# Eight-slot expert rings: VectorE's side steps placed half a round later, and its two v sums on slots 0 and 4

### Which function is being tuned?

```python
def peer_ffn(xn, w_pq, sub_keys, u_tab, v_tab):      # 256 tokens, D = 1024
    q = jnp.einsum('td,de->te', xt, w_pq).reshape(T, 8, 2, 128)
    s = jnp.einsum('thcd,hcnd->thcn', q, sub_keys)   # scores against 128 keys
    s_top, i_top = lax.top_k(s, 16)
    cand = s_top[:, :, 0, :, None] + s_top[:, :, 1, None, :]
    best, pos = lax.top_k(cand.reshape(T, 8, 256), 16)
    ids = ...                                        # 8 * 16 = 128 expert rows of each token
    gates = jax.nn.softmax(best, axis=-1)
    a = jax.nn.gelu(einsum('cd,chkd->chk', xc, u_tab[ids]), approximate=False)
    return einsum('chk,chkd->cd', gates * a, v_tab[ids])

def reference(...):
    h = x
    for layer in range(2):                           # 0: gated linear attention, 1: FoX attention
        hn = rmsnorm(h, norm_mix[layer])
        if layer == 1:
            k, v, c = shared_kv(h, kv_norm, kv_w, fox_b_f)
        h = h + (gla_mixer(hn, ...) if layer == 0 else fox_mixer(hn, ..., k, v, c))
        h = h + peer_ffn(rmsnorm(h, norm_ffn[layer]), ...)
    return rmsnorm(h, norm_final)
```

### What does the change do?

It sets the two `v` slots of a round that VectorE adds up to 0 and 4 (they were 2 and 3). VectorE adds one at the end of each half round, where it added both after its fifth dot. ScalarE waits for them half by half. In the programs of VectorE and ScalarE the side steps stand one half round later against the expert halves, in some places only partly; the order in which the PSUM pairs are taken and the place of the products of the first layer on TensorE are made to fit.

```diff
--- before.py
+++ after.py
@@ -32,7 +32,7 @@
 TWO = 2
 TWOS = RING // TWO
 ROUNDS = SLOTS // RING
-VEC_SLOTS = [2, 3]
+VEC_SLOTS = [0, 4]
 PE_SLOTS = [j for j in range(RING) if j not in VEC_SLOTS]
 VEC = len(VEC_SLOTS)
 QUARTER = ROUNDS // 4
@@ -186,18 +186,23 @@
     out.append((("r", 1), 2))
 
     turn(("route", 0, 0, 1), ("k", 1), ("route", 0, 0, 2), among=(0, 1))
-    turn("kdec", "state", ("q", 1), *[("level", 1, i) for i in range(LEVELS)], among=(0, 1))
-    turn(("o", 1), ("route", 0, 0, 3), ("T", "o0", 1), ("wo", 0, 1), ("T", "ffn0", 1), ("route", 0, 1, 0), ("route", 0, 1, 1),
+    turn("kdec", "state", ("q", 1), *[("level", 1, i) for i in range(6)], among=(0, 1))
+
+    level6 = 1 - out[-1][1]
+    out += [(("route", 0, 0, 3), 1 - level6), (("level", 1, 6), level6), (("level", 1, 7), level6), (("o", 1), level6)]
+    turn(("T", "o0", 1), ("wo", 0, 1), ("T", "ffn0", 1), ("route", 0, 1, 0), ("route", 0, 1, 1),
          among=(0, 1))
     for b in range(TILES):
         before = (0, 1) if b == 0 else (1, 0)
-        out += [(("T", "kv", b), 1), (("fl", b), 0), (("K", b), 1),
-                (("route", *before, 2), 0), (("V", b), 1), (("route", *before, 3), 0), (("Q", b), 1)]
+
+        x, y = out[-2][1], out[-1][1]
+        out += [(("T", "kv", b), x), (("fl", b), y), (("K", b), x),
+                (("route", *before, 2), y), (("V", b), x), (("route", *before, 3), y), (("Q", b), x)]
         if b == 0:
-            out += [(("keys", 1, 0), 0), (("keys", 1, 1), 0)]
-        out += [(("att", b, 0), 0), (("att", b, 1), 1), (("T", "o1", b), 0), (("wo", 1, b), 1),
-                (("gain", "ffn1", b), 0), (("T", "ffn1", b), 1), (("route", 1, b, 0), 0),
-                (("route", 1, b, 1), 1)]
+            out += [(("keys", 1, 0), y), (("keys", 1, 1), y)]
+        out += [(("att", b, 0), y), (("att", b, 1), x), (("T", "o1", b), y), (("wo", 1, b), x),
+                (("gain", "ffn1", b), y), (("T", "ffn1", b), x), (("route", 1, b, 0), y),
+                (("route", 1, b, 1), x)]
     turn(*[("route", 1, 1, j) for j in range(2, 4)], ("gain", "final", 0), ("gain", "final", 1), among=(0, 1))
     return out
 
@@ -843,16 +848,13 @@
                     nc.vector.scalar_tensor_tensor(
                         out=u_ring[:, j, :], in0=u_ring[:, j, :], scalar=1.0, in1=near,
                         op0=ALU.mult, op1=ALU.mult, accum_out=dots[:, j:j + 1]).then_inc(u_free, 1)
-                    if j != SUB:
-                        continue
-
-                    dve.wait_ge(gelu_ready, r * TWOS + TWOS // 2)
-                    for k, jv in enumerate(VEC_SLOTS):
-                        dve.wait_ge(v_loaded[jv], r * 16 + 16)
-                        dve.wait_ge(vec_free, r * VEC + (VEC + k))
-                        nc.vector.scalar_tensor_tensor(
-                            out=h[:, b, :], in0=v_ring[:, jv, :], scalar=weights_s[:, jv:jv + 1],
-                            in1=h[:, b, :], op0=ALU.mult, op1=ALU.add).then_inc(vec_free, 1)
+                jv = VEC_SLOTS[q]
+                dve.wait_ge(gelu_ready, r * TWOS + (jv // TWO + 1))
+                dve.wait_ge(v_loaded[jv], r * 16 + 16)
+                dve.wait_ge(vec_free, r * VEC + (VEC + q))
+                nc.vector.scalar_tensor_tensor(
+                    out=h[:, b, :], in0=v_ring[:, jv, :], scalar=weights_s[:, jv:jv + 1],
+                    in1=h[:, b, :], op0=ALU.mult, op1=ALU.add).then_inc(vec_free, 1)
 
             def experts(ph, first, last):
                 in_halves(dve, half, ph, first, last)
...
                 before = PHASES[ph]
                 bring_near(ph)
-                choose_pairs(*before, 1, [0])
                 experts(ph, 0, 1)
                 experts_end(ph - 1)
+                experts(ph, 1, 2)
+                first_fox(b)
+                choose_keys(*before, 1, [0])
+                experts(ph, 2, 3)
+                choose_keys(*before, 1, [1])
+                choose_pairs(*before, 1, [0])
+                experts(ph, 3, 4)
                 choose_pairs(*before, 1, [1])
                 gate_inputs(*before, 1)
-                experts(ph, 1, 2)
-                first_fox(b)
                 number(*before, 1, [0])
-                experts(ph, 2, 3)
+                experts(ph, 4, 5)
                 number(*before, 1, [1])
+                forget_gate(b)
+                experts(ph, 5, 6)
                 weigh(*before, 1)
-                experts(ph, 3, 5)
-                forget_gate(b)
-                experts(ph, 5, 7)
+                experts(ph, 6, 8)
                 choose_keys(*before, 2, [0])
-                experts(ph, 7, 8)
+                experts(ph, 8, 9)
                 choose_keys(*before, 2, [1])
                 choose_pairs(*before, 2, [0])
-                experts(ph, 8, 9)
+                experts(ph, 9, 10)
                 choose_pairs(*before, 2, [1])
                 gate_inputs(*before, 2)
...
                 number(*before, 3, [1])
-                weigh(*before, 3)
+
                 attention(b, ATT_AT[b][12])
                 for at in range(13, 20):
-                    experts(ph, at, at + 1)
+                    experts(ph, at + 1, at + 2)
                     attention(b, ATT_AT[b][at])
-                experts(ph, 20, 23)
+                    if at == 13:
+                        weigh(*before, 3)
+                experts(ph, 21, 24)
...
@@ -1219,8 +1226,7 @@
             def half(ph, r, q):
 
                 layer, b = PHASES[ph]
-                if q == 0:
-                    act.wait_ge(vec_free, r * VEC + VEC)
+                act.wait_ge(vec_free, r * VEC + (q + 1))
                 for t in range(q * SUB // TWO, (q + 1) * SUB // TWO):
                     slots = range(t * TWO, (t + 1) * TWO)
                     s = slice(t * TWO, (t + 1) * TWO)
...
@@ -1789,14 +1797,15 @@
             queries_gla(1, "q1", [1])
             experts(0, 8, 9)
             for i in range(LEVELS):
+                level(1, i)
                 experts(0, 9 + i, 10 + i)
-                level(1, i)
+                if i == 5:
+                    queries(0, 0, 3)
+                elif i == 6:
+                    scores(0, 0, 3)
             experts(0, 17, 18)
             gla_heads(1)
-            experts(0, 18, 19)
-            queries(0, 0, 3)
-            experts(0, 19, 20)
-            scores(0, 0, 3)
+            experts(0, 18, 20)
             transpose_rows(("o0", 1), rows)
             experts(0, 20, 21)
             pe.wait_ge(*freed(("T", "o0", 1)))
```

More of the change, by code:

```diff
@@ L974, in _ @@
             weigh(0, 0, 1)
-            experts(0, 4, 6)
+            experts(0, 4, 7)
             choose_keys(0, 0, 2)
-            experts(0, 6, 7)
+            experts(0, 7, 8)
             choose_pairs(0, 0, 2)
             gate_inputs(0, 0, 2)
-            experts(0, 7, 8)
+            experts(0, 8, 9)
             number(0, 0, 2)
             weigh(0, 0, 2)
-            experts(0, 8, 9)
             level_begin(1)
@@ L991, in _ @@
             nc.vector.tensor_tensor(qf, qf, qkT[:, 1, 0, :, :], ALU.mult).then_inc(z_ready, 1)
-            experts(0, 18, 20)
-            gla_out(1)
             choose_keys(0, 0, 3)
-            experts(0, 20, 21)
+            experts(0, 18, 19)
             choose_pairs(0, 0, 3)
             gate_inputs(0, 0, 3)
-            experts(0, 21, 22)
+            experts(0, 19, 20)
+            gla_out(1)
             number(0, 0, 3)
+            experts(0, 20, 21)
             weigh(0, 0, 3)
-            experts(0, 22, 23)
+            experts(0, 21, 24)
             residual(0, 1)
-            experts(0, 23, 24)
+            experts(0, 24, 25)
             norm(("ffn0", 1), xn[:, 1, :], NORMS.index(("ffn0", 1)))
-            experts(0, 24, 27)
+            experts(0, 25, 27)
             choose_keys(0, 1, 0)
@@ L1012, in _ @@
             weigh(0, 1, 0)
[L1013 to L1017, removed]
+            experts(0, 29, HALVES)
             for ph, b in ((1, 0), (2, 1)):
@@ L1044, in _ @@
                 number(*before, 2, [0])
-                experts(ph, 9, 10)
+                experts(ph, 10, 11)
                 number(*before, 2, [1])
+                choose_keys(*before, 3, [0])
+                experts(ph, 11, 12)
                 weigh(*before, 2)
-                choose_keys(*before, 3, [0])
-                experts(ph, 10, 11)
                 choose_keys(*before, 3, [1])
                 choose_pairs(*before, 3, [0])
-                experts(ph, 11, 12)
+                experts(ph, 12, 13)
                 choose_pairs(*before, 3, [1])
@@ L1055, in _ @@
                 number(*before, 3, [0])
-                experts(ph, 12, 13)
+                experts(ph, 13, 14)
                 number(*before, 3, [1])
-                weigh(*before, 3)
                 attention(b, ATT_AT[b][12])
                 for at in range(13, 20):
-                    experts(ph, at, at + 1)
+                    experts(ph, at + 1, at + 2)
                     attention(b, ATT_AT[b][at])
```

(83 more changed lines are left out.)

### What did one profiled run look like?

The page is one execution under the profiler, slowest core; times in us unless marked ns, Lnnn a source line. Parts: engine busy times, 40 slices in busy tenths (PEclk is TensorE's granted clock), DMA queues, the critical chain, the costliest instruction groups (busy, mean ns, idle before and its releaser), DMA issues.

```text
span 1783.0 us, 16092 instructions
## 1 busy us (share of the span) xinstructions
PE 1295.1 (73%) x4541; PEld 723.5 (41%) x4568; DVE 1110.6 (62%) x2405; ACT 555.5 (31%) x1526; POOL 1017.3 (57%) x1061
## 2 busy tenths in 40 slices
PE   9987874777874787877865588979877377656563
PEld 6555442343532545543352264635444144222221
DVE  4356775738588647656466757855459669755555
ACT  3312243423132412453222331355323212322222
POOL 2026666655566454565655645565656665666664
PEclk9999887888887999878997799988989788887787
DMA  9349999998999799998998979998998998999997
GB/s 356 107 162 359 371 364 380 354 367 329 407 405 366 285 363 353 409 371 322 402 393 311 353 297 419 419 380 330 361 418 346 354 356 292 366 390 344 369 375 285
DMA packets 186335, 623.58 MB, mean 350 GB/s; under 512 B 25600, under 2 KB 25600, under 8 KB 186256
## 3 DMA queue, kind: packets, MB, share of 16 engines
q0 software_dynamic: 147456, 536.94, 78.6%
q1 hardware_dynamic: 38800, 85.71, 12.9%
HBM read 621.53 MB, written 1.05 MB: 349 GB/s over the span
## 4 chain that ended last, share of the span: by engine, by line
PE 38%; DVE 18%; issue 15%; another core or an unknown queue 12%; DMA 7%; POOL 4%; ACT 4%; ACTq 0%; SPq 0%; DVEq 0%; POOLq 0%; PEldq 0%
PE acc L1655 19%; DVE u_ring L843 8%; PE pair L1508 5%; PE pair L1580 5%; PE pair L1495 5%; DMA u_ring<-in_peer_u,ids 3%; POOL v_ring L555 2%; DVE h L853 2%; POOL u_ring L541 2%; DMA wbuf<-in_fox_w_q 1%; ACT L1228 1%; DVE scratch L706 1%; ACT diag L1239 1%; DMA wbuf<-in_peer_w_q 1%
## 5 line engine op out<-in xcount | busy, mean ns | idle before, releaser
L1655 PE MATMUL acc<-v_ring,diag 128*128 128x512 f32 x1524 | 791.0, 675 | 348.2 <-ACT diag L1239 186.7
L555 POOL DMA_INDIRECT v_ring<-in_peer_v,ids x512 | 509.2, 995 | 479.4 <-PE acc L1655 281.8
L843 DVE SCALAR_TENSOR_TENSOR u_ring<-u_ring,pair 128x1024 f32<-128x1024 f32 x508 | 598.8, 1217 | 192.6 <-DMA u_ring<-in_peer_u,ids 156.9
L541 POOL DMA_INDIRECT u_ring<-in_peer_u,ids x512 | 495.0, 967 | 269.0 <-issue 245.5
L1655 PEld LDWEIGHTS acc<-v_ring,diag 128*128 128x128 f32 x1524 | 322.3, 219 | 763.9 <-issue 689.9
L1228 ACT ACTIVATE gelus<-dots 128x2 f32<-128x2 f32 x256 | 51.2, 200 | 549.2 <-DVE u_ring L843 355.1
L853 DVE SCALAR_TENSOR_TENSOR h<-v_ring,weights_s,h 128x1024 f32<-128x1024 f32 x128 | 164.3, 1284 | 34.9 <-ACT weights_s L1231 20.0
L1580 PE MATMUL pair<-xT,wbuf 128*128 128x128 f32 x896 | 120.8, 294 | 43.8 <-issue 21.2
L1239 ACT ACTIVATE diag<-ident,weights_s 128x128 f32<-128x128 f32 x381 | 132.9, 394 | 26.3 <-issue 14.6
L1231 ACT ACTIVATE weights_s<-gelus,gates 128x1 f32<-128x1 f32 x512 | 123.7, 287 | 34.4 <-issue 20.5
L1580 PEld LDWEIGHTS pair<-xT,wbuf 128*128 128x128 f32 x896 | 115.7, 208 | 38.9 <-issue 22.8
(11 more groups left out here) (199 smaller groups left out, 1074.6 us busy)
## 6 DMA issues: line engine op xcount, KB each, us to landing
wbuf<-in_peer_w_q SPq DMA_DIRECT2D x24, 1024.0 KB, 4.9
wbuf<-in_kv_w SPq DMA_DIRECT2D x10, 1024.0 KB, 8.6
u_ring<-in_peer_u,ids POOLq DMA_INDIRECT x512
v_ring<-in_peer_v,ids POOLq DMA_INDIRECT x512
wbuf<-in_fox_w_q SPq DMA_DIRECT2D x8, 1024.0 KB
wbuf<-in_fox_w_o SPq DMA_DIRECT2D x8, 1024.0 KB
wbuf<-in_gla_w_o SPq DMA_DIRECT2D x7, 1024.0 KB, 6.2
wbuf<-in_gla_w_in SPq DMA_DIRECT2D x6, 1024.0 KB, 8.9
```

The costliest lines, as they stand in the source:

```text
L541: pool.indirect_dma_start(u_ring[:, j, :], None, u_rows, bass.IndirectOffsetOnAxis(ap=ids[:, b, at:at + 1], axis=0)).then_inc(u_loaded[j], 16)
L555: pool.indirect_dma_start(v_ring[:, j, :], None, v_rows, bass.IndirectOffsetOnAxis(ap=ids[:, b, at:at + 1], axis=0)).then_inc(v_loaded[j], 16)
L843: nc.vector.scalar_tensor_tensor(out=u_ring[:, j, :], in0=u_ring[:, j, :], scalar=1.0, in1=near, op0=ALU.mult, op1=ALU.mult, accum_out=dot ...
L1655: ins = nc.tensor.matmul(acc[:, i, :], diag[:, k, :], v_ring[:, j, i * HALF:(i + 1) * HALF], start=False, stop=False)
```

### How long did it take before?

| | |
|---|---|
| time, median of 3 | 1783.19 us (1783.09 to 1790.97) |
| the profiled execution: time, span | 1784.79 us, 1783.0 us |
| busy: TensorE, VectorE, GpSimd, ScalarE | 1295.1, 1110.6, 1017.3, 555.5 us |
| read from HBM | 621.53 MB, 349 GB/s over the span |
| mean granted TensorE clock | 0.861 |

### Faster or slower?

New time over old: 0.9844, so faster.

The changed kernel took 1765.89 us, median of 6 runs (1750.8 to 1788.26), against 1783.14 us of the kernel before (1773.38 to 1793.97): a ratio of 0.9844, 95% interval 0.9802 to 0.9886. The two medians alone give 0.990; the ratio leaves out runs over 1.5% above their kernel's fastest, as 1780 and 1788 us here. Set beside the kernel before on two more occasions, the change gave 0.9994 (0.9963 to 1.0026) and 0.9919 (0.9876 to 0.9962). Two of the three comparisons say faster and one cannot tell; the gain lies somewhere between nothing and 1.6%. The differences of the medians are 17, 7 and 12 us.

A forecast was written before the change was run, and what follows sets the result against it. The prediction took transfers to set the pace, with room where buffers free late and few gathers are outstanding. Its sum was 1783 - 10 - 12 + 6 - 1 = 1766 us, 8 times in 10 within 1745 to 1790.

The forecast's parts named there:

- the transfers, with room because the rate swings between 285 and 419 GB/s at the same busy share: Whole kernel: gathered rows fill 78.6% of queue time; time can change where buffers free late and too few gathers are outstanding.
- VectorE's two sums, one at the end of each half with its weight long made: VectorE's v sums: waits of 20.0 us for weights and GpSimd's 18.4 us shrink, slots free earlier; about 10 us gained.
- VectorE's later routing steps meet finished products: Before the first top-8 search: VectorE's 118.4 us idle, chained to TensorE and GpSimd waits, shrinks; about 12 us gained.
- The steps one half later cost 6 us: Routing, now closer to its deadline in the next phase, was counted as 6 us lost.
- strongest way to the other side: Both attention phases: late results hold TensorE's queue, two waits of about 9 us each, half the gain kept; 1808 us; slower 0.15.
- The last half has one sum fewer: End of the kernel: one VectorE sum fewer in the last half saves 1.3 us.
- Slots and steps add up: Whole sum: the 10 us for the moved sums and 12 us for later routing steps were subtracted together, without an interaction term.

### Why was the prediction right in its time and wrong in its terms?

The forecast was 1766 us; 1765.89 was measured. That the two agree to a fraction of a us is luck: three terms of the sum were wrong and their errors cancelled, and on two other occasions the same kernel took 1780.48 and 1782.07 us. The gain comes mainly from the new order of the side steps and of the products that TensorE makes for them, in two stages. In the linear attention stage, half rounds 20 to 24 took 48 to 50 us in every kernel with the new order there and 58 to 61 with the old one. In the second attention phase, half rounds 64 to 96, it took 410 to 417 us against 420 to 425, and that only with the new slots as well (the steps without them: one trace, 424.5 us). A loss of 11 us in the first attention phase paid for much of it.

1. *What bounds the kernel: the transfers, with room because the rate swings between 285 and 419 GB/s at the same busy share.* Right in the main. Where the time moved, the queues' state moved with it: in the kernel before they were 0.44 busy at 140 GB/s from 400 to 410 us, in the changed one full (a share of 1.03 by the profile) at 417 GB/s. One reading was wrong: both slices at 285 GB/s show the queues 7 tenths busy and not 9, so part of the swing is idle queues. The Trainium skill, "DMA: Bandwidth & Descriptors", section "🔬 Bandwidth", has a single core reading 16 MB in one transfer at 425 GB/s; the traces' best slices, 419 GB/s over 44 us, agree. It has about 358 GB/s for each core when both cores of a pair stream; here one core runs, and no run shows that case.

2. *VectorE's two sums, one at the end of each half with its weight long made, are worth 10 us.* Wrong, and this is the step that failed. The weight was not long made. With slots 0 and 4 alone the kernel took 1788.99 us against 1787.34, and VectorE's idle for ScalarE's weights rose from 20.0 us in 4 waits to 169.2 in 26; with slots 2 and 3 it stayed at 5.8 us in the new order. The slots were freed earlier as forecast (GpSimd's 18.4 us of waits for these sums were gone from that kernel), but it brought nothing. I had reasoned from the dots alone (two more dots of 1.22 us follow those that the weight needs), and forgot that ScalarE too works in order and comes to the gelu only behind its own side steps. In the old order a dot and the side step between two halves stood between the weights' dots and the sums; now a sum stands directly behind the fourth dot of each half. That this is why the wait is so much longer is read from the programs; that the slots bring it is shown. Most of this idle only took the place of another wait. With the weights left out, the v sums' idle fell to 13.0 us, and that before the dots for the u gathers rose to 274.4 us and that for scores to 75.8; the kernel took 0.9927 of the time before, which the changed kernel's own three ratios (0.9844, 0.9994, 0.9919) enclose.

3. *VectorE's later routing steps meet finished products, and a tenth of 118.4 us of idle is gained, 12 us.* The idle fell to some 30 us as forecast, but the gain did not come in the way that was told, and the size was right only by accident. One wait of 17.4 us, for the last scores of tile 0 in the linear attention stage, was followed by queues nearly dry, and its removal gave 13 us in four half rounds, of which up to 7 had been lost in the twenty before. For that step nothing was put later: the change has TensorE make these scores four half rounds earlier and VectorE search them two earlier. No run has the one without the other, so how much each of these moves brings is open. The longest of these waits, 19.5 us in the first attention phase, is gone too and gained nothing that shows: the queues had stayed at 0.98 and 0.99 behind it, and half rounds 24 to 52, where it stood, took 387 to 389 us against 385. With the new slots alone the idle fell to 63.7 us and with the moved steps alone to 62.2, and neither kernel gained (1788.99 and 1798.68 us against 1787.34). A tenth of a sum over the whole kernel was no estimate; the waits that matter are those behind which the queues run dry.

4. *The steps one half later cost 6 us.* Under-sized, and put in the wrong place: I named the routing's deadline. The cost came from the first attention phase, where half rounds 52 to 60 took 114 us against 103. With only the steps of the attention, of its output projection and of the norm behind it put back there, these half rounds took 98.9 us and the kernel 1767.93 us against 1782.07, 14 us less by the medians. The records show TensorE standing 10.9 us for a softmax, whose maximum VectorE makes a half round later in the new order, and 9.4 us without a gather behind it. But VectorE itself idled 6.2 of these us before the maximum, for attention scores whose semaphore came 10 us after their recorded end, so that inner chain is not settled. The prediction's strongest way to the other side had the attention's waits, four of 9 us over both attention phases; the runs showed a loss of 11 us in the first of them and none in the second.

5. *The last half has one sum fewer, 1.3 us.* This held in two of three traces: from the last half round's first gather to the end took 25.6 us before and 24.2 and 24.0 in the change (25.7 in the third trace).

6. *Slots and steps add up.* This was assumed without a word. By medians of runs beside each other the slots cost 2 us, the steps 11, and both together gained 7; the ratios (1.0026, 1.0014, 0.9994) overlap, so the totals suggest it and do not show it. The traces place it in half rounds 64 to 96 (424.6, 424.5 and, with both, 410 to 417 us). Which wait makes the two depend on each other there was not isolated and stays open, as does the total gain: three comparisons gave 7, 12 and 17 us.

### What carries over to other kernels?

- When engines with fixed programs share a ring, look for the stretches where the queues run dry, and follow each back to the one wait behind it. Here one wait of 17.4 us was worth 13 us, one of 19.5 us nothing that shows, and 150 us of new idle on VectorE could not be priced.
- A step whose input is late can be helped from the other side, by making the input earlier, as with the scores here; a step whose output another in-order engine waits for is hurt by being put later. Decide by step: the attention, a ping-pong of three engines, cost 15 us in eight half rounds, and with it put back the kernel was 14 us faster than the whole change by the medians.
- Read from the diff which way each step moved before a gain is put down to "later": the step that paid here had moved earlier, on three engines.
- Before counting a result as "long made", check the program of the engine that makes it, not only when its inputs are ready.

### What did the runs show of the hardware?

- The length of a wait does not say whether the gather queues run dry. Behind VectorE's wait of 17.4 us they were 0.44 busy, behind its wait of 19.5 us they were 0.98 and 0.99, and in the 10 us with most of GpSimd's wait of 9.4 us they were 0.53 busy.
- TensorE's records are to be read with care. In one trace of the changed kernel three v products end at 846.4, 848.1 and 849.8 us by the records, but their semaphore was raised for them at 857.86, 857.92 and 857.98; GpSimd, which waited for a slot, issued at 858.1, and the sync engine's weight load, free since 844.7 us by the records, at 857.7. The attention scores of the first attention phase, recorded to end at 803.3 us in another trace and told of at 813.5, were late in the same way. The Trainium skill, "Perfetto Trace Analysis", section "Tensor Engine Instruction (MATMUL, LD_WEIGHTS)", says that the profiler works the end of a matmul out from the instruction's size. The late issues here agree with that, and do not prove it; what held TensorE in these places stays open.
